# Expert selection: token rows for the dots in PSUM, scores copied to SBUF in halves, list entries picked by the bits of their place

### Which function is being tuned?

```python
def peer(xn, wq, keys, u_tab, v_tab):
    ...
    def one(xi):
        q = (xi @ wq).reshape(blk, PEER_HEADS, 2, PEER_QDIM // 2)
        s = jnp.einsum('nhcd,hckd->nhck', q, keys).astype(jnp.float32)
        top_s, top_i = lax.top_k(s, PEER_TOPK)
        cand_s = (top_s[:, :, 0, :, None] + top_s[:, :, 1, None, :]).reshape(blk, PEER_HEADS, PEER_TOPK * PEER_TOPK)
        cand_i = (top_i[:, :, 0, :, None] * N_KEYS + top_i[:, :, 1, None, :]).reshape(blk, PEER_HEADS, PEER_TOPK * PEER_TOPK)
        sel_s, sel_pos = lax.top_k(cand_s, PEER_TOPK)
        idx = jnp.take_along_axis(cand_i, sel_pos, axis=-1)
        gate = jax.nn.softmax(sel_s, axis=-1)
        u = jnp.take(u_tab, idx, axis=0)
        act = jax.nn.gelu(jnp.einsum('nhkd,nd->nhk', u, xi).astype(jnp.float32))
        wgt = (gate * act).astype(xi.dtype)
        return jnp.einsum('nhk,nhkd->nd', wgt, jnp.take(v_tab, idx, axis=0))
```

### Which lines change?

The constants and the dots: 20 dots for each tile after the first, before 23, so that 80 of the 160 lie in the selection stage (before 92) and 80 in the gate stage. The token rows of the first 128 dots lie in PSUM (`x_turn`, two banks), those of the other 32 in SBUF as before. The scores of a tile are computed in two halves into half as many PSUM banks, ScalarE copies each half to SBUF, and the top-8 steps read SBUF. The dots stand one by one between the steps. Row fetches begin three keys later. The entries of the lists are picked in four steps by the four bits of their place (predicated copies), where before 16 comparisons and four additions did it. In the gate stage one operand is read from `sel` itself and one buffer is allocated after two others.

```diff
 DOTS_LAST = 8
-DOTS_BY_TILE = 23
+DOTS_BY_TILE = 20
 PAIR_BLOCKS = ((0, 1, 16), (1, 4, 8), (4, 8, 4), (8, 16, 1))
...
         g, row = self.first + n, self.fetched[:, n % self.RING, :]
         dve.wait_ge(self.u_got[n % self.RING], 16 * (n // self.RING + 1))
-        dve.tensor_tensor_reduce(row, row, self.x_rows[:, int(g >= NG), :], 1.0, 0.0, ALU.mult, ALU.add, self.row_s[:, g:g + 1])\
+        dve.tensor_tensor_reduce(row, row, self.x_rows[int(g >= NG)][:], 1.0, 0.0, ALU.mult, ALU.add, self.row_s[:, g:g + 1])\
            .then_inc(self.dotted, 1)
...
             xs = sb(middle, "xs", [P, 2, DC, P])
-            x_rows = xs[:].rearrange("p k c n -> p k (c n)")
+            x_turn = middle.enter_context(nc.psum_tensor(f"{nm}_x_turn", [P, D], F32))
+            x_extra = xs[:, 1, :, :].rearrange("p c n -> p (c n)")
...
-        cand = st.sb("cand", [P, PH, PAIRS])
-        work2 = work[:, 0:PH, 0:PAIRS]
+        pairs = st.sb("pairs", [P, 2, PH, PAIRS])
+        cand = pairs[:, 0, :, :]
+        work2 = pairs[:, 1, :, :]
...
-        hits = st.sb("hits", [P, PK, PH, 2, PK], BF16)
+        abi = cut[:].rearrange("p c h k -> p (c h k)")
+        bits = pairs[:].rearrange("p c h (a n) -> p (c h a n)", a=1).bitcast(U32).rearrange("p (b n) -> p b n", b=4)
+        pick = st.sb("pick", [P, NQ * PK, PK // 2])
...
-        spare = st.sb("spare", [P, 1])
-        sc = st.ps("sc", [P, NQ, P])
+        spare = st.sb("spare", [P, 2])
+        sc = st.ps("sc", [P, NQ // 2, P])
         acts = Activities(st, dr, layer, xn, 0, KEYS_SELECT, 4, 3, 3)
...
             @block.gpsimd
             def _(pool):
+                LATE = 3
                 fetched = 0
                 acts.rest(pool, 0)
                 acts.rest(pool, 1)
                 for n in range(KEYS_SELECT):
                     acts.rest(pool, n + 2)
-                    if n == starts[1]:
+                    since = n - starts[1] - LATE
+                    if since == 0:
                         pool.wait_ge(rows_ready, 1)
-                    while n >= starts[1] and fetched * (KEYS_SELECT - starts[1]) < dots.count * (n + 1 - starts[1]):
+                    while since >= 0 and fetched * (KEYS_SELECT - starts[1] - LATE) < dots.count * (since + 1):
                         dots.fetch(pool, fetched)
                         fetched += 1
...
+                def keep_scores(o, half):
+                    if o and half == 0:
+                        act.wait_ge(sc_read, o)
+                    act.wait_ge(scored, 2 * o + half + 1)
+                    act.activation(work[:, half * PH:(half + 1) * PH, :], sc[:], ACT.Copy).then_inc(sc_kept, 1)
+
+                def start_pick(o):
+                    act.wait_ge(listed, o + 1)
+                    if o:
+                        act.wait_ge(picked, o)
+                    act.activation(pick[:].rearrange("p (n k) w -> p n k w", k=PK),
+                                   topf[:, :, 0:PK // 2].unsqueeze(2).to_broadcast([P, NQ, PK, PK // 2]), ACT.Copy)\
+                       .then_inc(pick_ready, 1)
+
                 act.wait_ge(xs_turned, 1)
-                act.activation(x_rows.rearrange("p k (c d) -> p (k c) d", d=P), sc[:], ACT.Copy).then_inc(xs_kept, 1)
+                act.activation(x_extra.rearrange("p (c n) -> p c n", n=P), sc[:], ACT.Copy).then_inc(xs_kept, 1)
+                keep_scores(0, 0)
+                keep_scores(0, 1)
                 acts.high(act, 0)
                 acts.high(act, 1)
                 for n in range(KEYS_SELECT):
                     o, k = place(n)
                     acts.high(act, n + 2)
                     acts.gelu(act, n)
+                    if k == KEYS_BY_TILE[o] - 5:
+                        start_pick(o)
                     if k == KEYS_BY_TILE[o] - 4:
                         act.wait_ge(sv_ready, o + 1)
                         act.activation(res[:, 2, :, :], sv[:], ACT.Exp).then_inc(gates_exp, 1)
+                    if k == KEYS_BY_TILE[o] - 3 and o + 1 < NT:
+                        keep_scores(o + 1, 0)
+                    if k == KEYS_BY_TILE[o] - 2 and o + 1 < NT:
+                        keep_scores(o + 1, 1)
                     if k == 4 and o == 2:
                         keep_extra()
...
                     last.then_inc(turned, 1)
 
-                for k in range(2):
-                    for c in range(DC):
-                        last = pe.transpose(sc[:, k * DC + c, :], xs[:, k, c, :], cst["ident"])
+                for c in range(DC):
+                    last = pe.transpose(sc[:, c, :], xs[:, 1, c, :], cst["ident"])
                 last.then_inc(xs_turned, 1)
+                for c in range(DC):
+                    last = pe.transpose(x_turn[:, c * P:(c + 1) * P], xs[:, 0, c, :], cst["ident"])
+                last.then_inc(xs_turned, 1)
+                pe.wait_ge(keys_in, 16)
                 pe.wait_ge(xs_kept, 1)
-                pe.wait_ge(keys_in, 16)
-                score(0)
+                score(0, 0)
+                score(0, 1)
                 for n in range(KEYS_SELECT):
                     o, k = place(n)
                     acts.score(pe, n)
-                    if k == 3 and o + 1 < NT:
-                        pe.wait_ge(sc_read, o + 1)
-                        score(o + 1)
+                    if k == KEYS_BY_TILE[o] - 4 and o + 1 < NT:
+                        score(o + 1, 0)
+                    if k == KEYS_BY_TILE[o] - 2 and o + 1 < NT:
+                        score(o + 1, 1)
                     if k == 3 and o >= 2:
                         turn(o - 1)
...
-                def dots_here(o, k0, k1):
-                    if o == 0:
-                        return
-                    if o == 1 and k0 == 0:
-                        dve.wait_ge(xs_kept, 1)
-                    for k in range(k0, k1):
-                        dots.dot(dve, (o - 1) * DOTS_BY_TILE + k)
+                done = 0
+
+                def dots_here(o, count):
+                    nonlocal done
+                    for _ in range(min(count, o * DOTS_BY_TILE - done)):
+                        if done == 0:
+                            dve.wait_ge(xs_turned, 2)
+                        dots.dot(dve, done)
+                        done += 1
...
                 def tile(o):
-                    wait_apart(dve, scored, o + 1, spare[:])
+                    for half in range(2):
+                        wait_apart(dve, sc_kept, 2 * o + half + 1, spare[:, half:half + 1])
+                        for n in range(half * PH, (half + 1) * PH):
+                            dve.max(top[:, n, 0:8], work[:, n, :])
+                        if o >= 2:
+                            dots_here(o, 1)
+                    dve.drain()
                     for n in range(NQ):
-                        dve.max(top[:, n, 0:8], sc[:, n, :])
-                    dve.drain()
-                    for n in range(NQ):
-                        dve.max_index(topi[:, n, 0:8], top[:, n, 0:8], sc[:, n, :])
-                        last = dve.match_replace(work[:, n, :], top[:, n, 0:8], sc[:, n, :], -3e38)
-                    last.then_inc(sc_read, 1)
+                        dve.max_index(topi[:, n, 0:8], top[:, n, 0:8], work[:, n, :])
+                        dve.match_replace(work[:, n, :], top[:, n, 0:8], work[:, n, :], -3e38)
+                        if n % 6 == 5:
+                            dots_here(o, 1)
                     dve.drain()
                     for n in range(NQ):
                         dve.max(top[:, n, 8:16], work[:, n, :])
+                    dots_here(o, 1)
                     dve.drain()
                     for n in range(NQ):
-                        dve.max_index(topi[:, n, 8:16], top[:, n, 8:16], work[:, n, :])
-                    dve.drain()
-                    dve.tensor_copy(topf[:], topi[:])
+                        last = dve.max_index(topi[:, n, 8:16], top[:, n, 8:16], work[:, n, :])
+                        if n == PH:
+                            dots_here(o, 1)
+                    last.then_inc(sc_read, 1)
+                    dve.drain()
+                    dve.tensor_copy(topf[:], topi[:]).then_inc(listed, 1)
                     pair = top[:].rearrange("p (h c) k -> p h c k", c=2)
                     first = 0
                     for a0, a1, nb in PAIR_BLOCKS:
...
-                    dots_here(o, 0, 3)
+                    dots_here(o, 2)
                     dve.drain()
                     for n in range(PH):
                         dve.max(sv[:, n, 0:8], cand[:, n, :])
-                    dots_here(o, 3, 5)
+                    dots_here(o, 1)
                     dve.drain()
                     for n in range(PH):
                         dve.max_index(pos[:, n, 0:8], sv[:, n, 0:8], cand[:, n, :])
                         dve.match_replace(work2[:, n, :], sv[:, n, 0:8], cand[:, n, :], -3e38)
+                    dots_here(o, 1)
                     dve.drain()
                     for n in range(PH):
```

(92 more changed lines are left out.)

### What did one profiled run look like?

How to read it: one execution, slowest core, us unless ns; L and a number is a source line. 1 busy time by engine, 2 the same in 40 slices (tenths; PEclk the granted TensorE clock), 3 DMA queues, 4 the chain that set the end, 5 groups by cost and what they waited for, 6 DMA issues and landing times. The chain is left out here.

```text
span 4456.2 us, 59256 instructions
## 1 busy us (share of the span) xinstructions
PE 3920.7 (88%) x22235; PEld 3694.9 (83%) x22235; DVE 3150.3 (71%) x6224; ACT 1639.4 (37%) x2974; POOL 1568.1 (35%) x976
## 2 busy tenths in 40 slices
PE   6878799777899899999897698998877998999997
PEld 5865699777799899999895466997777998999997
DVE  7872429999788788887413713389998876888883
ACT  4430123222577433333311510332224775333332
POOL 1200236666322333332320211356664223333332
PEclk8985899888899999999998787998888999999998
DMA  2110125666677999997121221156766778999982
GB/s 97 49 40 22 57 86 194 222 220 224 233 295 293 338 355 355 356 355 256 48 72 52 107 76 49 66 176 223 231 220 242 284 299 318 354 355 356 356 281 74
DMA packets 407762, 922.96 MB, mean 207 GB/s; under 512 B 27287, under 2 KB 200151, under 8 KB 403128
## 3 DMA queue, kind: packets, MB, share of 16 engines
q1 hardware_dynamic: 310712, 566.85, 36.8%
q0 software_dynamic: 96768, 352.36, 22.5%
HBM read 799.55 MB, written 119.55 MB: 206 GB/s over the span
## 5 line engine op out<-in xcount | busy, mean ns | idle before, releaser
L199 PE MATMUL p1e_y_ps<-p1e_w,p1e_v_parts 128*128 128x416 f32 x3072 | 582.5, 352 | 12.8 <-DVE p1e_w L182 12.8
L199 PE MATMUL p0e_y_ps<-p0e_w,p0e_v_parts 128*128 128x416 f32 x3072 | 581.9, 351 | 12.6 <-DVE p0e_w L182 12.6
L199 PEld LDWEIGHTS p1e_y_ps<-p1e_w,p1e_v_parts 128*128 128x128 f32 x3072 | 576.8, 188 | 18.6 <-issue 13.2
L199 PEld LDWEIGHTS p0e_y_ps<-p0e_w,p0e_v_parts 128*128 128x128 f32 x3072 | 576.2, 188 | 18.3 <-issue 12.9
L199 PE MATMUL p0s_s_ps<-p_xn,p0s_u_parts 128*128 128x416 f32 x1824 | 373.1, 368 | 68.9 <-POOL p0s_u_parts L182 68.9
L199 PE MATMUL p1s_s_ps<-p_xn,p1s_u_parts 128*128 128x416 f32 x1824 | 373.8, 369 | 67.0 <-POOL p1s_u_parts L182 67.0
L199 PEld LDWEIGHTS p0s_s_ps<-p_xn,p0s_u_parts 128*128 128x128 f32 x1824 | 362.7, 201 | 77.5 <-POOL p0s_u_parts L182 73.7
L199 PEld LDWEIGHTS p1s_s_ps<-p_xn,p1s_u_parts 128*128 128x128 f32 x1824 | 362.7, 201 | 76.2 <-POOL p1s_u_parts L182 72.6
L2346 POOL DMA_INDIRECT p1e_fetched<-peer_v_dram,p_row_v x160 | 213.9, 1337 | 381.0 <-DVE p1e_total L2389 347.7
L2346 POOL DMA_INDIRECT p0e_fetched<-peer_v_dram,p_row_v x160 | 213.5, 1334 | 378.3 <-DVE p0e_total L2389 347.4
L199 PE MATMUL p0g_s_ps<-p_xn,p0g_u_parts 128*128 128x416 f32 x1248 | 249.8, 356 | 7.2 <-DVE p0g_u_parts L182 7.2
(11 more groups left out here) (687 smaller groups left out, 8272.3 us busy)
## 6 DMA issues: line engine op xcount, KB each, us to landing
p0s_ut<-peer_ut_dram SPq DMA_DIRECT2D x76, 512.0 KB, 4.9
p1s_ut<-peer_ut_dram SPq DMA_DIRECT2D x76, 512.0 KB, 4.9
p0v_vt<-peer_v_dram SPq DMA_DIRECT2D x32, 1024.0 KB
p0v_grid<-peer_v_dram SPq DMA_DIRECT2D x32, 1024.0 KB
p1v_vt<-peer_v_dram SPq DMA_DIRECT2D x32, 1024.0 KB
p1v_grid<-peer_v_dram SPq DMA_DIRECT2D x32, 1024.0 KB, 15.5
p0g_ut<-peer_ut_dram SPq DMA_DIRECT2D x52, 512.0 KB, 10.1
gates<-p0v_grid SPq DMA_DIRECT2D x13, 2048.0 KB, 8.7
```

Of the source, the lines that this page charges most:

```text
L199: last = pe.matmul(out(a), weights(wp).bitcast(F32R), moving(xp, a).bitcast(F32R), start=start and m == 0, stop=stop and m == len(PRODUCTS ...
```

### What were the times without the change?

| | us |
|---|---|
| time, median of 3 runs (lowest, highest) | 4459.88 (4438.61, 4464.3) |
| time of the profiled execution | 4458.02 |
| span in the profile | 4456.2 |
| PE busy | 3920.7 (88%) |
| VectorE (DVE) busy | 3150.3 (71%) |
| ScalarE (ACT) busy | 1639.4 (37%) |
| GpSimd (POOL) busy | 1568.1 (35%) |
| selection stage of layer 0, dense keys, from and to | 667.5 to 1146.5 |
| dots in the gate stage of layer 0 end | 1505.4 |
| mean granted TensorE clock, share of full speed | 0.918 |

### What did the forecast say?

The prediction took VectorE to bound the selection stage, keeping TensorE waiting. Per layer, 70 us of waits plus 15 from the clock minus 5 in the gate stage gave 80, 160 in both: 4300 us, range 4250 to 4385.

### Faster or slower?

The kernel now needs 3.7% less time.

The changed kernel takes 4285.73 us (median of 4, 4281.3 to 4297.93); the kernel before, run beside it, 4452.84 us (4438.61 to 4464.3). The ratio is 0.9631 with a 95% interval of 0.9593 to 0.9668: 167 us less, 3.7%. The forecast was 4300 us, 4250 to 4385.

A forecast was written before the change was run, and what follows sets the result against it.

The forecast's parts named there:

- Dots at 1220 ns from PSUM: Selection stage, VectorE: with one operand in PSUM the dots were expected to take near 1220 ns, against an average of 1881.
- 61 us less per layer from that: Selection stage, VectorE: saving expected from the faster dots, 92 x 0.66, or 61 us less per layer.
- The moved dots, 15 us of VectorE per layer: Twelve dots moved from the selection stage to the gate stage were to take another 15 us off VectorE per layer.
- The pick by bits, 52 and 25 us out and 35 us in: Selection stage, VectorE: comparisons (51.8 us) and additions (about 25) go; predicated copies and bits cost perhaps 35.
- way to the other side: Slower case: dots, copies and bit operations collide, ScalarE blocks, TensorE starves; some 30 us more per layer, 4520 us; slower: 0.04.
- the forecast's sum for VectorE, 115 us: VectorE was to lose some 115 us of the selection stage's work per layer, about 29 us per tile.
- VectorE as the cause of both waits of TensorE: Selection stage: VectorE taken to cause TensorE's waits of 68.9 us for rests and 19.5 us for the scores' PSUM.
- VectorE falls below TensorE's pace, near 75 of 80 us for a tile: Selection stage: VectorE was to fall from about 100 to near 75 us per tile, under TensorE's roughly 80.
- TensorE's waits, 70 of 88 us per layer gone, and 15 us from the clock: Selection stage: of TensorE's 88 us of waits perhaps 70 go; a fuller clock shortens its matmuls by about 15.
- The gate stage pays 5 us: Gate stage: cost of twelve more dots counted as 5 us, since VectorE idles 67.1 us there for ScalarE.

### Why was the prediction right, and where its terms were wrong?

**The time, and what bound the stage: right in the main.** The kernel took 4285.7 us, 14 under the forecast of 4300 and inside 4250 to 4385. The forecast said that VectorE paces the selection stage, and that TensorE waits for rests since GpSimd's fetches stand in front of them, waiting for dots. The traces bear it out: VectorE's busy time in the stage of layer 0 went from 454.2 to 351.3 us, 103 less (forecast: 115), and the stage from 494.2 to 399.0 us.

**The main cause.** VectorE's operations, the dots above all, waited for GpSimd's subtractions, and GpSimd's fetches, with the rests behind them, waited for the dots. Three parts of the change relieve this. From the kernel before (4452.8 us), with one part added to the other: 20 dots for each tile in the selection stage and not 23 gave 89 us (4363.5); score halves, pick by bits and later fetches together cost 37 (4400.4); spreading the dots gave 40 (4360.5); token rows in PSUM gave 75 (4285.7). Undone alone in the changed kernel, the token rows in PSUM were worth 75 us, the moved dots 44 and the spreading 41. The size of the moved dots' share thus depends on the order. The other two hardly do: the spreading gave 40 us with the token rows in SBUF and 41 with them in PSUM, and the rows in PSUM 75 us with the dots spread and 73 with them in clusters (4400.4 to 4327.1).

**Dots at 1220 ns from PSUM: right. 61 us less per layer from that: too much for this part alone.** They measured 1219 ns. The 61 us were worked out for 92 dots at the old mean of 1881 ns. With the rows put back in SBUF and all else as in the changed kernel, there are 80 dots with a mean of 1693 ns, and some take up to 3620: 37.9 us more in layer 0, 40.5 in layer 1, and 37.4 us of time per layer. The evidence for even times from PSUM was thin: of the 16 operations of 758 ns in the query stage of layer 0 only four ran while GpSimd subtracted. Those four took 758 ns too, and the inference held.

**The moved dots, 15 us of VectorE per layer: right after the other parts, too small before them.** The forecast counted 12 dots at 1220 ns. Put back in the changed kernel they cost VectorE 15.3 us in layer 0. Taken out of the kernel before, where the dots met the subtractions, they gave 37.0 us of VectorE and 44 us of time per layer. What was missed in both is that the time moves by more than VectorE's work: with the 15.3 us the stage was 30.1 us longer, and GpSimd stood 71.0 us in front of its fetches, not 33.6; with the 37.0 us less it was 43.2 us shorter.

**The pick by bits, 52 and 25 us out and 35 us in: the term that failed, by its size.** It measured 83.7 us out and 69.9 in, 14 us less for VectorE and not 42. The predicated copies collide with GpSimd as the dots did: the one of 256 elements averaged 2353 ns, and took 1230 where no subtraction ran beside it. The forecast named this collision in its way to the other side and left it out of the sum. With the comparisons back the kernel took 4281.7 us, the same. That the forecast's sum for VectorE, 115 us, came near the measured 103 is in part luck. From kernel to kernel, with one part added to the other, VectorE's busy time in layer 0 fell by 37.0 us with the moved dots (forecast 15), by 5.5 with halves, pick and later fetches (forecast 42 for the pick), by 22.8 with the dots spread (nothing forecast) and by 37.6 with the rows in PSUM (forecast 61).

**VectorE as the cause of both waits of TensorE: not all of it.** With the dots in clusters again the changed kernel took 4327.1 us, 41 more, while VectorE had less work (342.6 us against 351.3). There GpSimd stood up to 20.3 us in front of a fetch, and TensorE waited 38.0 us for rests, not 5.8. The places of the dots are a cause beside VectorE's load, and the forecast had no term for them.

**VectorE falls below TensorE's pace, near 75 of 80 us for a tile: not quite.** In the two middle tiles of layer 0 VectorE was busy 78.0 of 81 and 77.3 of 80 us, TensorE 77.8 and 78.0. Both are full, and three dots more for each tile cost 44 us.

**TensorE's waits, 70 of 88 us per layer gone, and 15 us from the clock: right in total.** The waits for rests and scores went from 88.4 to 5.8 us, but those for the finished lists rose from 6.7 to 23.4 us, a net 65.9. The dense matmuls' busy time in layer 0 fell from 373.1 to 352.9 us, 20 us, as the granted clock went from 0.88 to 0.96 over the stage.

**The gate stage pays 5 us: right.** Its dense keys took 343.4 us and not 341.3, with 12 more dots, as VectorE had idle time there (its wait for ScalarE fell from 67.1 to 53.2 us), and the stage to its end 3.5 us more. With the 12 dots put back into the selection stage it took 6.6 us less. A cost at the other end was missed: the first dense key of the selection stage starts 6.2 us later in layer 0, behind two copies of scores. So layer 0 gained 95.2 - 6.2 - 3.5 = 85.5 us, where the forecast had 70 + 15 - 5 = 80.

### What carries over to other kernels?

Where an operation on one engine is held up by another engine's, price it by what it costs beside that engine, and look at the maximum of its durations, not only at the median: in the kernel before the dots of this stage had a median of 1222 ns and a maximum of 3944. Moving a few such operations to a stage where the other engine is quiet can be worth more than their undisturbed time: 12 dots of 1.22 us are 14.6 us, and their move gave 22 to 44 us per layer. One operand in PSUM gave 37. When an engine's in-order queue holds both transfers that wait for a ring and work that feeds TensorE, spread the consumers that free the ring; and when a change has several parts, try the one-constant part alone first, since here it gave 88 of the 167 us by itself, while the pick by bits, a large part of the diff, held none.

### What did the runs show of the hardware that was not expected?

**A short operation can take the time of a long one.** An operation of line 1994 in one tile of the changed kernel, then the same in the next tile with its neighbours (start, length in us, engine, line, operation), and GpSimd's subtraction below them:

```profile
962.83 0.29 DVE L1994 TENSOR_TENSOR p0s_abf<-p0s_tmp 128x128 f32<-128x128 f32 x1
...
1041.91 0.29 DVE L1992 SCALAR_TENSOR_TENSOR p0s_tmp<-p0s_cutf,p0s_tmp 128x128 f32<-128x128 f32 x1
1042.28 2.96 DVE L1994 TENSOR_TENSOR p0s_abf<-p0s_tmp 128x128 f32<-128x128 f32 x1
...
1046.68 0.29 DVE L2002 TENSOR_TENSOR p0s_tmp<-p0s_tmp 128x128 f32<-128x128 f32 x1
...
1042.67 2.42 POOL L182 TENSOR_TENSOR p0s_u_parts<-p0s_ut,p0s_u_parts 128x1024 fp32r<-128x1024 f32 x1
```

The same operation takes 0.29 us in one tile and 2.96 us in the next, beside a subtraction of 2.42 us, and ends 0.15 us behind it (1045.24 and 1045.09 us). By the trace it had started 0.39 us before the subtraction; why it still had to wait is open.

**An operation with a single input in SBUF can wait as well.** The cast to integers for the pick has one input. Its median is 297 ns; once it started together with a subtraction and took 2.54 us:

```profile
964.94 2.54 DVE L2077 CAST p0s_cut<-p0s_abf 128x256 uint32<-128x256 f32 x1
```

```profile
964.93 2.40 POOL L182 TENSOR_TENSOR p0s_u_parts<-p0s_ut,p0s_u_parts 128x1024 fp32r<-128x1024 f32 x1 [1.66 <-ACT p0s_u_parts L177]
```

So the dots' even times with one input in SBUF and one in PSUM do not carry over to every operation with one input in SBUF.

**Predicated copies with short inner runs do not get cheaper with their size.** In the last tile of layer 0 of the changed kernel, where no subtraction ran beside them (1024, 512 and 256 elements as 256 runs of 4, 2 and 1):

```profile
1054.70 1.23 DVE L2092 COPY_PREDICATED p0s_pick<-p0s_pairs,p0s_pick 128x1024 f32<-128x1024 uint32 x1
...
1057.16 1.24 DVE L2092 COPY_PREDICATED p0s_pick<-p0s_pairs,p0s_pick 128x512 f32<-128x512 uint32 x1
...
1059.55 1.23 DVE L2092 COPY_PREDICATED p0s_pick<-p0s_pairs,p0s_pick 128x256 f32<-128x256 uint32 x1
```

The one of 2048 elements, in runs of 8, took 2.43 us there. Whether the runs or the strides set the 1.23 us was not tried.

**Reading the scores from SBUF was hardly faster than from PSUM.** The index search over 128 scores averaged 293 ns from PSUM before and 285 ns from SBUF after.
